# More experts' first products among the gates, more seven-product pairs, and a split Hyena projection

### What is the reference?

```python
def first_block(x, ...):
    x = x + 0.5 * rmsnorm(swiglu(rmsnorm(x, g_pre_ffn1), w_gu1, w_down1), g_post_ffn1)
    h = rmsnorm(x, g_pre_mix)                      # norm passage 2
    ...                                            # oa, od: two attentions
    merged = sigmoid(ga) * (oa @ w_proj_a) + sigmoid(gb) * (od @ w_proj_b)
    x = x + rmsnorm(merged @ w_out, g_post_mix)
    h = rmsnorm(x, g_pre_ffn2)                     # norm passage 4
    return x + 0.5 * rmsnorm(swiglu(h, w_gu2, w_down2), g_post_ffn2)

# second block
y_hy = (fft_long_conv(v * x1, k_full, skip) * x0) @ w_proj      # Hyena projection
y_rg = ((h_f + h_b) * gelu(rg_g)) @ w_rg_out
h = h + (sigmoid(gl_1) * y_hy + sigmoid(gl_2) * y_rg) @ w_out

def peer(x, wq, keys, u_tab, v_tab):               # x: (B, L, 1024), top 16 of 16384, 8 heads
    ...
    act = gelu(einsum('td,tkd->tk', xt, u_tab[et])) * gt        # first products
    return einsum('tk,tkd->td', act, v_tab[et])                 # second products
```

### What was edited?

The last experts' loop of pairs is gone: 126 experts have their first products ahead of the second ones, the two last alone stand at the end, and the seven-product stretch runs to expert 126, 18 groups in place of 15. `hyout` is split like the other products. `proj_b` runs over its two halves of the contraction outermost. In norm passages 2 and 4 the reciprocal stands in the middle of the low parts, and the row sum of passage 2 is taken inside the opening matmuls.

```diff
-NA = 120
+NA = 126
-SEVEN_FROM, SEVEN_TO = 18, NA - 12
+SEVEN_FROM, SEVEN_TO = 18, NA
-FIVE = ("rgg", "gl", "rgout", "out2")
+FIVE = ("rgg", "gl", "hyout", "rgout", "out2")
...
-            elif name in ("ffn1", "ffn2") and r >= 4 and r % 3 == 1 or name == "ffn1" and r < 2:
+            elif name in ("ffn1", "ffn2") and r >= (4 if name == "ffn1" else 7) and r % 3 == 1 or name == "ffn1" and r < 2:
...
                 if n == KT - 1:
+                    hi_to(START["ffn2"] + 4)
                     root(3, T)
...
-            hi_to(START["ffn2"] + 4)
             root(4, T)
+            A(spare, eps_full, ACT.Silu)
+            hi_to(START["ffn2"] + 5)
...
-                if n < 12:
-                    hi_to(START["gl"] + n + 4)
-                elif n == 12:
+                if n == 12:
+                    act_e.wait_ge(hy_ready, HYT)
+                    A(hy_parts[0][:, :, :], hu[:, 4:8, 0:T], ACT.Copy).then_inc(branch_hi, 1)
+                elif n == 14:
...
+            def lows_and_inverse(n, use, name):
+
+                add_squares(n)
+                for k in range(KT):
+                    if k == KT // 2:
+                        inverse(n, T)
+                    scaled_lo(use, k, name)
...
-            add_squares(4, lambda k: scaled_lo(2, k - 3, "g_pre_ffn2") if k >= 3 else None)
-            for k in range(KT - 3, KT):
-                scaled_lo(2, k, "g_pre_ffn2")
-            lo(START["ffn2"] + 4)
+            lows_and_inverse(4, 2, "g_pre_ffn2")
...
+            dve.wait_ge(branch_hi, 1)
+            V.tensor_tensor(hy_parts[1][:, :, :], hu[:, 4:8, 0:T], hy_parts[0][:, :, :].bitcast(F32), ALU.subtract).then_inc(branch_lo, 1)
+            for n in range(HYT):
+                lo(START["hyout"] + n)
...
-            for e in (NA, NA + 1):
+            def key_of(e):
                 dve.wait_ge(chunk_done, base + NA + e - 1)
...
+            dve.wait_ge(sums_kept, 4)
+            add_kept(0)
+            lo(base + expert_v(NA))
+            add_kept(1)
+            dve.wait_ge(xt_ready, 2)
+            add_kept(2)
+            add_kept(3)
+            key_of(NA)
+            lo(base + expert_v(NA + 1))
+            dve.wait_ge(xt_ready, 4)
+            add_kept(4)
+            add_kept(5)
+            key_of(NA + 1)
+            add_kept(6)
+            add_kept(7)
...
-            opening(START["qk"], ..., KT, 2, (0, 0, 0, 2))
+            opening(START["qk"], ..., KT, 2, (0, 0, 0, 2), sum_at=6, spread_at=8)
...
-            pe.wait_ge(od_ready, DIL_H // 2)
-
             pe.wait_ge(oa_ready, DA_H)
-            for n in range(KT):
-                c = START["proj_b"] + n // 4
-                ins = tile_whole(c, acc(n), lambda k: odt[:, k, :], 2, (n % 4) * 2 * P)
+            for k in range(2):
+                pe.wait_ge(od_ready, k + 1)
+                for n in range(KT):
+                    ...
+                    ins = M(acc(n), ring[:, c % NS, at:at + P], odt[:, k, :], start=(k == 0 and n % 2 == 0), stop=(k == 1), skip_group_check=True)
...
-            pe.wait_ge(hy_ready, HYT)
+            pe.wait_ge(branch_lo, 1)
             for n in range(KT):
-                ins = tile_whole(START["hyout"] + n // 2, acc(n), lambda k: hu[:, 4 + k, 0:T], 4, (n % 2) * 4 * P)
+                c = START["hyout"] + n // 2
+                if n % 2 == 0:
+                    low(c)
+                for k in range(HYT):
+                    ins = product(acc(n), c, (n % 2) * HYT * P + k * P, (hy_parts[0][:, k, :], hy_parts[1][:, k, :]), k == 0, k == HYT - 1)
...
             turn_tokens(0)
             first(NA)
+            turn_tokens(1)
             first(NA + 1)
-            second(NA)
-            turn_tokens(1)
-            if N_PAIRS > 1:
-                with pe.Fori(0, N_PAIRS - 1) as i:
-                    for m in range(2, 8):
-                        pe.wait_ge(gelu_ready, i * 6 + (NA + m - 1))
-                        first(NA + m, i, 6)
-                        second(NA + m - 1, i=i, step=6)
...
```

More of the change, by code:

```diff
@@ L84, in _split_plan @@
             who = "pool"
-            if name in ("proj_b", "rggate", "hyout"):
+            if name in ("proj_b", "rggate"):
                 who = None
@@ L189, in build @@
         gg_parts = over("gg_parts", "arena", RT * (3 * L + 2 * T), [P, 2, RT, T])
+        HU_AT = RT * (5 * L + 4 * T)
+        hy_parts = over("hy_hi", "arena", HU_AT + 8 * L, [P, HYT, T]), over("hy_lo", "arena", HU_AT, [P, HYT, T])
         peer_split = over("peer_split", "aux", 0, [P, NW * CW + 6 * T])
@@ L309, in build @@
         s = Space(arena, TOP_AT)
-        assert N_EARLY <= 88 and N_EARLY % 6 == 0 and NA % 6 == 0 and (NK - 2 - NA) % 6 == 0
+        assert N_EARLY <= 88 and N_EARLY % 6 == 0 and NA % 6 == 0 and NA == NK - 2
         sc = s.take(2, 16, NK)
@@ L344, in build @@
         oa_hi, oa_lo, merged_hi, merged_lo = sem("oa_hi"), sem("oa_lo"), sem("merged_hi"), sem("merged_lo")
-        gg_hi, gg_lo, merged2_hi, merged2_lo = sem("gg_hi"), sem("gg_lo"), sem("merged2_hi"), sem("merged2_lo")
+        branch_hi, branch_lo, merged2_hi, merged2_lo = sem("branch_hi"), sem("branch_lo"), sem("merged2_hi"), sem("merged2_lo")
         loaded_mask, loaded_keys = sem("loaded_mask"), sem("loaded_keys")
@@ L489, in sevens @@
             return (e - SEVEN_FROM) // 6
-        N_PAIRS = (NK - 2 - NA) // 6
         LEAD, AFTER = 3, 2
@@ L600, in ffn @@
             def ffn(base, first):
-                for r in range(first, 4):
+                for r in range(first, 4 if first else 5):
                     lo(base + r)
@@ L656, in _ @@
             lo(base + expert_u(NA + 1))
-            with pool.Fori(0, N_PAIRS) as i:
-                for m in range(2, 8):
-                    lo(base + expert_u(NA + m), i, 12, 6)
         @block.scalar
@@ L1007, in _ @@
                 A(sgl[:, n, :], side_bank(n)[:, 0:T], ACT.Sigmoid, bias=col("b_gate_2", n)).then_inc(gl_sig, 1)
-                if n < 12:
-                    hi_to(START["gl"] + n + 4)
-                elif n == 12:
+                if n == 12:
+                    act_e.wait_ge(hy_ready, HYT)
+                    A(hy_parts[0][:, :, :], hu[:, 4:8, 0:T], ACT.Copy).then_inc(branch_hi, 1)
+                elif n == 14:
                     act_e.wait_ge(rg_ready, 1)
-                    A(gg_parts[:, 0, :, :], gg[:, :, :], ACT.Copy).then_inc(gg_hi, 1)
+                    A(gg_parts[:, 0, :, :], gg[:, :, :], ACT.Copy).then_inc(branch_hi, 1)
+                hi_to(START["gl"] + n + 4)
             hi_to(START["rgout"] + 3)
@@ L1154, in _ @@
             hi(base + 2 * NA + 3)
+            tokens_out(1)
             expert(base + expert_u(NA + 1) + 1, 1)
[L1156 to L1163, removed]
             sqrt_table()
@@ L1209, in inverse_root @@
             def inverse_root(n, w):
-                if n != 6:
+                if n not in (2, 4, 6):
                     inverse(n, w)
@@ L1405, in _ @@
             residual_by_token(0, START["ffn1"], "g_post_ffn1")
-            add_squares(2, lambda k: scaled_lo(1, k - 3, "g_pre_mix") if k >= 3 else None)
-            for k in range(KT - 3, KT):
-                scaled_lo(1, k, "g_pre_mix")
+            lows_and_inverse(2, 1, "g_pre_mix")
             keep_rstd(2)
             dve.wait_ge(rope_sin, 2)
-            V.scalar_tensor_tensor(query_s, rope_s, DH ** -0.5, rstd_out[:, 0:T], ALU.mult, ALU.mult)
-            link(V.scalar_tensor_tensor(query_c, rope_c, DH ** -0.5, rstd_out[:, 0:T], ALU.mult, ALU.mult))
+            V.scalar_tensor_tensor(query_s, rope_s, DH ** -0.5, rstd(T), ALU.mult, ALU.mult)
+            link(V.scalar_tensor_tensor(query_c, rope_c, DH ** -0.5, rstd(T), ALU.mult, ALU.mult))
             def between(n):
@@ L1478, in _ @@
                 if n == 0:
-                    link(V.tensor_tensor(rope_s, rope_s, rstd_out[:, 0:T], ALU.mult))
-                    link(V.tensor_tensor(rope_c, rope_c, rstd_out[:, 0:T], ALU.mult))
+                    link(V.tensor_tensor(rope_s, rope_s, rstd(T), ALU.mult))
+                    link(V.tensor_tensor(rope_c, rope_c, rstd(T), ALU.mult))
             def gate_scale(n):
@@ L1763, in _ @@
                 lo(gl_at + n)
+            dve.wait_ge(branch_hi, 1)
+            V.tensor_tensor(hy_parts[1][:, :, :], hu[:, 4:8, 0:T], hy_parts[0][:, :, :].bitcast(F32), ALU.subtract).then_inc(branch_lo, 1)
+            for n in range(HYT):
+                lo(START["hyout"] + n)
             lo(out_at)
-            dve.wait_ge(gg_hi, 1)
-            V.tensor_tensor(gg_parts[:, 1, :, :], gg[:, :, :], gg_parts[:, 0, :, :].bitcast(F32), ALU.subtract).then_inc(gg_lo, 1)
+            dve.wait_ge(branch_hi, 2)
+            V.tensor_tensor(gg_parts[:, 1, :, :], gg[:, :, :], gg_parts[:, 0, :, :].bitcast(F32), ALU.subtract).then_inc(branch_lo, 1)
             lo(out_at + 1)
@@ L2040, in add_kept @@
                 x00, x01, x10, x11 = (x_tok[:, t, b * 512:(b + 1) * 512] for t in range(2) for b in range(2))
```

(34 more changed lines are left out.)

### What does the profiler show before the change?

How to read it: one execution, slowest core, us unless ns; L and a number is a source line. 1 busy time by engine, 2 the same in 40 slices (tenths; PEclk the granted TensorE clock), 3 DMA queues, 4 the chain that set the end, 5 groups by cost and what they waited for, 6 DMA issues and landing times.

```text
span 1753.4 us, 33915 instructions
## 1 busy us (share of the span) xinstructions
PE 1724.3 (98%) x12058; PEld 1585.3 (90%) x12058; DVE 1324.2 (76%) x2360; ACT 894.2 (51%) x1436; POOL 675.6 (39%) x280
## 2 busy tenths in 40 slices
PE   9999999999999999999999999999999999999998
PEld 8999888888989998988999999999999888888887
DVE  6765797576356657789565999888889789999846
ACT  5444533556454446675344555444444456666644
POOL 4666586743766665740026889200000000000022
PEclk9999999999999999999999999999999999999999
DMA  7655544522545553544554555444444555655553
GB/s 250 207 191 183 175 165 146 191 100 94 171 154 187 184 191 131 194 143 135 179 170 159 178 186 173 159 145 143 145 145 145 179 193 194 201 197 198 195 182 104
DMA packets 85773, 296.32 MB, mean 169 GB/s; under 512 B 10485, under 2 KB 14550, under 8 KB 85543
## 3 DMA queue, kind: packets, MB, share of 16 engines
q1 hardware_dynamic: 82688, 290.82, 49.9%
q10 hardware_dynamic: 2982, 4.09, 0.8%
HBM read 293.83 MB, written 1.05 MB: 168 GB/s over the span
## 4 chain that ended last, share of the span: by engine, by line
PE 71%; POOL 10%; issue 10%; DVE 7%; ACT 2%; DMA 0%; POOLq 0%; SPq 0%; DVEq 0%; ACTq 0%
PE ps L2143 12%; PE ps L2145 12%; PE ps L2144 12%; POOL ring_lo L590 10%; PE ps L2679 5%; PE ps L2680 5%; PE ps L2681 5%; PE ps L2721 3%; PE ps L2262 2%; PE ps L2382 2%; PE ps L2263 2%; PE ps L2264 2%; PE ps L2749 1%; PE ps L2750 1%; PE ps L2751 1%
## 5 line engine op out<-in xcount | busy, mean ns | idle before, releaser
L2145 PE MATMUL ps<-h_hi,ring_lo 128*128 128x256 f32 (+1 forms) x2432 | 684.5, 281 | 0.0
L2145 PEld LDWEIGHTS ps<-h_hi,ring_lo 128*128 128x128 f32 x2432 | 458.6, 189 | 0.0
L590 POOL TENSOR_TENSOR ring_lo<-ring,peer_split 128x1024 fp32r<-128x1024 f32 x57 | 144.4, 2533 | 624.8 <-ACT peer_split L719 619.1
L590 POOL TENSOR_TENSOR ring_lo<-ring,main_hi 128x1024 fp32r<-128x1024 f32 x115 | 288.8, 2511 | 191.8 <-ACT main_hi L719 170.9
L590 POOL TENSOR_TENSOR ring_lo<-ring,more_hi 128x1024 fp32r<-128x1024 f32 x87 | 223.4, 2568 | 200.3 <-ACT more_hi L719 195.4
L2143 PE MATMUL ps<-h_hi,peer_split 128*128 128x256 f32 x1024 | 293.8, 287 | 2.1 <-POOL ring_lo L590 2.1
L2144 PE MATMUL ps<-h_lo,peer_split 128*128 128x256 f32 x1024 | 287.4, 281 | 0.0
L719 ACT ACTIVATE peer_split<-ring 128x1024 fp32r<-128x1024 f32 x241 | 252.6, 1048 | 40.6 <-PE ps L2681 40.6
L1317 DVE TENSOR_TENSOR ring_lo<-ring,peer_split 128x1024 fp32r<-128x1024 f32 x184 | 226.7, 1232 | 60.2 <-ACT peer_split L719 60.1
L719 ACT ACTIVATE main_hi<-ring 128x1024 fp32r<-128x1024 f32 x156 | 164.5, 1057 | 119.4 <-DMA ring<-in_stream 92.4
L2143 PE MATMUL ps<-h_hi,main_hi 128*128 128x256 f32 (+1 forms) x776 | 222.0, 286 | 1.9 <-DVE ring_lo L1317 1.1
(11 more groups left out here) (499 smaller groups left out, 3645.9 us busy)
## 6 DMA issues: line engine op xcount, KB each, us to landing
ring<-in_stream SPq DMA_DIRECT2D x550, 512.0 KB, 3.3
x<-in_x SPq DMA_DIRECT2D x4, 256.0 KB, 5.1
arena<-in_decay ACTq DMA_DIRECT2D x4, 256.0 KB
arena<-in_keys ACTq DMA_DIRECT2D x1, 1024.0 KB, 5.4
out<-h SPq DMA_DIRECT2D x4, 256.0 KB, 2.7
arena<-in_mask ACTq DMA_DIRECT2D x1, 768.0 KB, 4.6
aux<-in_dft ACTq DMA_DIRECT2D x4, 72.0 KB
arena<-in_filter_w ACTq DMA_DIRECT2D x1, 260.0 KB
```

The lines of the kernel that those rows point to most:

```text
L590: nc.gpsimd.tensor_tensor(ring_lo[:, c % NS, :], ring[:, c % NS, :], hi_part(c).bitcast(F32), ALU.subtract).then_inc(lo_pool, 1)
L2145: return M(out, w_lo, parts[0], start=False, stop=stop, skip_group_check=True)
```

### How fast was the old version?

| what | value |
|---|---|
| time, median of 3 | 1755.81 us |
| time of the profiled execution | 1755.27 us |
| its span | 1753.4 us |
| PE busy | 1724.3 us (98%) |
| DVE busy | 1324.2 us (76%) |
| ACT busy | 894.2 us (51%) |
| POOL busy | 675.6 us (39%) |
| L2145, 128x256 matmul of split parts, mean of one | 281 ns, x2432 |
| L2679, 128x512 matmul of the second products, mean of one | 397 ns, x392 |
| L1317, DVE low part of a chunk, mean of one | 1232 ns |
| L719, ACT high part of a chunk, mean of one | 1048 ns |

### What was expected?

TensorE, busy 98% of the span, was taken as the bound; 2.1 us (matmuls) + 2.5 (Hyena projection) + 3 (waits) - 0.5 (crowded end) = 7.1 us saved gave 1748.7 us, 1744 to 1754 in 8 cases of 10.

### Did it help?

New time over old: 0.9936, so faster.

The changed kernel takes 1744.47 us (median of 5 executions, 1742.29 to 1746.95) beside 1754.3 us of the kernel before (median of 5, 1753.78 to 1760.62). The ratio is 0.9936 with a 95% interval of 0.9922 to 0.9949: 0.64% faster, and the interval lies wholly beyond half a per cent.

What follows compares the result with a forecast made beforehand.

Steps and rivals of the forecast that it cites:

- the likeliest case: Whole kernel: time within 0.5% of the kernel before, chance 0.58; faster by over 0.5% had 0.37.
- the term for the end: Last experts: nine matmuls fewer save 2.1 us, part of 2.5 us of waits goes, 0.5 us lost to VectorE.
- the reordered projection: Native projection: the changed order takes most of the 1.0 us wait ahead of it, perhaps another 0.5 us.
- a crowded VectorE: Short end: eight sums, two low parts and two key chains within about 12 us of matmuls cost 0.5 us.
- a sum of 3 us for all waits: Waits at native projection, rope factors, spread roots and ahead of the end's second products: 3 us saved together.
- the Hyena projection: Hyena projection: 64 plain f32 rows, 13.7 us, become 96 split rows, 11.2 us; 2.5 us less.
- The roots ahead of the second feed-forward pair: Spread roots of the norm: the change takes about half of the 1.0 us wait before them.
- The rope factors: Rotations behind the rope factors: the change can take the 1.3 us wait there.
- The way to a slower kernel: Experts' gates: VectorE becomes last, TensorE waits some 20 us more than saved, 1768 us; slower by over 0.5% had 0.05.

### Why the prediction missed

The forecast was 1748.7 us, 7.1 us or 0.4% faster, with "within half a per cent" as the likeliest case. The kernel was measured at 1744.47 us beside 1754.3 us, a ratio of 0.9936 (0.9922 to 0.9949): faster by over half a per cent. The time lies at the low edge of the range given (1744 to 1754); the likeliest case was the wrong one. That the time is inside the range is partly luck: the term for the end was too small by 3.7 us, and the reordered projection, forecast at 1.0 us or more, gave nothing.

**The main cause is the end of the kernel.** From the experts' gates to the end the kernel before took 634.1 us in four traces with that code, and 628.8 or 628.9 us in all three with the same new end: 5.3 us of gain, and with the end changed alone the kernel took 1748.17 us beside 1755.09 (ratio 0.9968, which is 5.6 us). Nine matmuls of 0.231 us are 2.1 of them. This was tested apart: with the new end but two groups of seven products fewer the stretch was 630.3 us, 1.5 us more for six matmuls. The other 3.2 us are seams, the places where TensorE passes from one product to the next and has to wait or starts late. All four traces with the old end have the same two waits for VectorE's low parts, 2.5 us; all four with a new end have none. From start to start of the matmuls the two waits took 2.85 us, and 0.2 us more went with the first matmul behind each. The longer wait, 1.96 us, came of a low part of VectorE's that took 3.39 us in place of 1.23, as it began 0.05 us behind one of GpSimd's; the shorter one, 0.56 us, of a low part that began late behind ScalarE's high part. That the loop as a whole makes the waits is shown by taking it away; the cause of each is read from the trace and wasn't tested by itself.

**The step that failed** is the term for the end. The forecast gave it 2.1 us of matmuls, less 0.5 us for a crowded VectorE, and an unnamed part of the 2.5 us of waits inside a sum of 3 us for all waits. The other items of that sum (1.0, 0.5, 1.3 and half of 1.0 us) already make 3.3 us, so nothing was left in it for the end. The crowding cost nothing, and the seams were worth 3.2 us: the term was 1.6 us, and measured 5.3. Both waits stand in the loop that the change takes away, and all of their time went with it.

**Right in size: the Hyena projection.** 2.5 us were forecast from the distances of 0.214 and 0.117 us between starts. The projection itself went from 13.6 to 11.4 us, and its stretch from about 181.1 us (three traces, unsplit, full clock behind the norm at 912 us) to 178.4 and 178.5 us: 2.6 us. With the projection split alone, and the clock fallen behind that norm in both traces, it went from 182.6 to 180.2 us, so 2.4 us are its own; the 0.2 us more stand ahead of it. TensorE has no new wait for its added splits.

**The waits of the passages**, forecast as about 3 us together with a part of the end's:
- The native projection (`proj_b`, in plain f32) was to save 1.0 us or more by its new order. It saved nothing: TensorE stands 0.92 us in place of 0.96 ahead of it. The new order lets the first half go without the second pair of heads of its own attention. But ahead of both halves TensorE still waits for the eighth scaled head of the other attention, and VectorE scales that one behind its copy of the second pair (L1537), for which it waits for TensorE. So the old wait stands in the way as before:

```profile
431.85 0.42 DVE L1537 COPY arena<-ps 128x256 f32<-128x256 f32 x1 [1.23 <-PE ps L2467]
432.19 0.47 DVE L1565 SCALAR_TENSOR_TENSOR arena<-arena,cols,ps 128x256 f32<-128x256 f32 x1
...
432.71 1.56 PE L2505 MATMUL ps<-arena,ring 128*128 128x256 f32 x6 [0.92 <-DVE arena L1565]
```

- The roots ahead of the second feed-forward pair (the square roots of the norm) were to save half a microsecond. They saved 1.0 (284.9 to 283.9 us in two traces, up to the end of that pair). In the third trace with this code it is 284.7 us: the two delays in this norm, 0.5 and 1.1 us from start to start, are gone there too, but 0.8 us are lost one norm earlier, where the high part that the change moved ahead of a root waited 0.84 us for its chunk.
- The rope factors were to save 1.3 us. What they save depends on the execution. In two of five traces the old passage is as early at the value products as the new one (297.8 and 298.1 beside 297.9 us), in three it is 2 us late, because VectorE's scaling of the factors was held 2.5 us by a low part of GpSimd's in place of 0.42. The new passage takes the scale from PSUM; there the two operations took 0.42 us each, in the changed kernel with a low part of GpSimd's running, and the passage was early in all three traces that have it.
- And 2 us gained there can be lost again. In the profiled execution of the changed kernel TensorE came 2.0 us earlier to the value products, waited 2.4 us there for a rotation behind VectorE's chain of small operations, and then ran for 3 us at half the clock: 4.0 us lost. With the chain moved behind the last rotation both were gone and the span was 1741.5 us beside 1745.2; the median, 1743.51 beside 1744.47 us, isn't clear of the spread. The wait is no property of the new passage: it also came, with 2.1 us, in a kernel that had only its Hyena projection split.

**The way to a slower kernel**, VectorE last among the gates and a time of 1768 us, didn't come: TensorE is busy for all of the 270 us between 1116 and 1386 us, and VectorE for 228 of them.

So the parts that repeat are 5.3 + 2.6 + 1.0 = 8.9 us; the medians are 9.8 us apart, and the lowest spans of the two kernels, 1750.0 (of 22) and 1740.5 us (of 5), 9.5 us. The difference of the profiled spans, 8.2 us, is 8.9 + 2.0 (the old passage late) + 1.6 (the clock fell behind the norm at 912 us in the trace before) - 4.0 (wait and clock at the value products after) - 0.3 of small shifts.

### What carries over to other kernels?

A wait of an engine in the list belongs to a place: look it up on the timeline, and if the change removes the loop it stands in, count all of it. Where an order of products is changed to save a wait, follow every wait ahead of the first product: here a second one hung on the same copy. And when a stretch is made earlier, ask what the next join (the place where one engine needs another's result) waits for; a chain of small operations that nobody waits for yet may be the next limit, and it costs one line to put it behind what is awaited.

### What was not expected of the hardware?

- Some operations of GpSimd and VectorE exclude each other for whole instructions. An operation of VectorE on SBUF that started 0.16 us behind a low part of GpSimd's took 2.54 us, and the same operation started 0.02 us ahead of one took 0.42 us. With an operand in PSUM it took 0.42 us each time. The Trainium skill, "SBUF — State Buffer", section "SBUF: two separate sides", says so: the pair of ports that the two share is an exclusive lock, held for the whole instruction, against a GpSimd operation that reads SBUF where VectorE's has two inputs in SBUF, and also where VectorE's runs in a mode that uses two ports. The traces agree for two inputs. They also show an operation with one tensor input held, a TENSOR_SCALAR of 128x16 that took 2.38 us in place of 0.17; whether it ran in such a mode no trace shows.
- This turns a delay of 0.2 us into one of 2 us and back. With identical code up to there, the chain of 25 small operations was held 8 times in one trace and 9 times in another (21.1 against 23.9 us of busy time); the last rotation ended at 319.6 and at 322.5 us, and only in the second did TensorE wait, 2.4 us.
- The granted clock fell to half after a wait of 1.4 us (at 914 us, 1.5 to 1.6 us lost) or didn't, in kernels with the same code there: 0.71 in the mean of 914 to 918 us in the kernel before, 1.00 in the same kernel with only a chain of VectorE's moved 600 us earlier. After 2.4 us of standing at the value products it fell in one trace, after 2.1 us in another it didn't.
